# Narrow sums between wide products, and PSUM sums begun by transposes

## The diff under test

Three things change in TensorE's order; the other engines keep their programs. In block 5 the 16 key-norm products no longer stand ahead of the block, but go in ones and twos between the wide products of its second half. In block 32 the 16 products that sum the convolution's variance, so far behind its first half, are treated likewise, so that two group-norm steps now run ahead of them; the product that broadcasts the deviation moves from behind block 32 to behind the first half of block 33. The residual is put into PSUM by transposes, where it was by products with the identity.

```diff
@@ -415,12 +415,22 @@
                 for c in range(DC // 2):
                     mm3(o[:, :], wH[:, n % WSPL, c, :], wL[:, n % WSPL, c, :], hH[:, c, :], hL[:, c, :], c == 0, False)
 
-            def second_half(n):
+            def second_half(n, beside=None):
                 o = bank[6 + n % 2]
                 for c in range(DC // 2, DC):
-                    last = mm3(o[:, :], wH[:, n % WSPL, c, :], wL[:, n % WSPL, c, :], hH[:, c, :], hL[:, c, :],
-                               False, c == DC - 1)
+                    w, l = wH[:, n % WSPL, c, :], wL[:, n % WSPL, c, :]
+                    mm(o[:, :], w, hH[:, c, :], False, False)
+                    if beside:
+                        beside(4 * (c - DC // 2), 2)
+                    mm(o[:, :], w, hL[:, c, :], False, False)
+                    if beside:
+                        beside(4 * (c - DC // 2) + 2, 1)
+                    last = mm(o[:, :], l, hH[:, c, :], False, c == DC - 1)
+                    if beside and c < DC - 1:
+                        beside(4 * (c - DC // 2) + 3, 1)
                 last.then_inc(fill_sem(f"w{n}"), 1)
+                if beside:
+                    beside(15, 1)
 
             def whole(n):
                 first_half(n)
@@ -445,11 +455,15 @@
 
                 u = begin_unit("knorm")
                 pe.wait_ge(kk_squared, CB)
-                for t in range(TT):
-                    for i in range(CB):
+
+                def some(k0, n):
+                    for k in range(k0, k0 + n):
+                        t, i = divmod(k, CB)
                         last = mm(u[:, 0, t * HEADS:(t + 1) * HEADS], sqk[:, i, tile(t)], sel[:, i, :],
-                                  t == 0 and i == 0, t == TT - 1 and i == CB - 1)
-                last.then_inc(fill_sem("knorm"), 1)
+                                  k == 0, k == TT * CB - 1)
+                    if k == TT * CB - 1:
+                        last.then_inc(fill_sem("knorm"), 1)
+                return some
 
             def to_channels(o, col):
 
@@ -647,11 +661,14 @@
             def conv_square():
                 u = begin_unit("cvar")
                 pe.wait_ge(cy_sq, CB)
-                for t in range(TT):
-                    for i in range(CB):
-                        last = mm(u[:, 0, t:t + 1], csq[:, i, tile(t)], C(C_M512)[:, 0:1],
-                                  t == 0 and i == 0, t == TT - 1 and i == CB - 1)
-                last.then_inc(fill_sem("cvar"), 1)
+
+                def some(k0, n):
+                    for k in range(k0, k0 + n):
+                        t, i = divmod(k, CB)
+                        last = mm(u[:, 0, t:t + 1], csq[:, i, tile(t)], C(C_M512)[:, 0:1], k == 0, k == TT * CB - 1)
+                    if k == TT * CB - 1:
+                        last.then_inc(fill_sem("cvar"), 1)
+                return some
 
             def conv_back():
                 u = begin_unit("cdev")
@@ -665,8 +682,10 @@
             pe.wait_ge(s_small, 32)
             for n in range(W_CONV):
                 if n == 5:
-                    key_norms()
-                elif n == 6:
+                    first_half(n)
+                    second_half(n, key_norms())
+                    continue
+                if n == 6:
                     pe.wait_ge(lora_ready, 2)
                     low_rank(0)
                 elif n == 7:
@@ -751,14 +770,13 @@
             centre(2)
             first_half(32)
             state_out(3)
-            conv_square()
             group_square(2)
             centre(3)
-            second_half(32)
-            conv_back()
+            second_half(32, conv_square())
             group_back(2)
             group_square(3)
             first_half(33)
+            conv_back()
             group_back(3)
             second_half(33)
             whole(34)
@@ -875,8 +893,8 @@
             pe.wait_ge(wst_ready, 2 + 16 * WI)
             for t in range(DT):
                 for c in range(DC):
-                    last = mm(acc[t][:, c // 4, (c % 4) * P:(c % 4 + 1) * P], x1[:, c, tile(t)], C(C_ID),
-                              c % 4 == 0, False)
+                    last = pe.matmul(acc[t][:, c // 4, (c % 4) * P:(c % 4 + 1) * P], x1[:, c, tile(t)], C(C_ID),
+                                     start=c % 4 == 0, stop=False, is_transpose=True, skip_group_check=True)
             last.then_inc(acc_begun, 1)
             pe.sem_inc(unit_done, G)
```

## The computation

```python
proj = rmsnorm(x) @ w_in                       # conv, rwkv k/r/v, low-rank and gate columns
# convolution branch
y = depthwise_conv(glu)
var = mean(square(y - mean(y)))                # over 512 channels, one per token
yn = (y - mean) * rsqrt(var + LN_EPS) * ln_g + ln_b
# rwkv branch
kk = k * k_k
kk = kk / max(norm(kk, per head), 1e-12)       # one norm per token and head
...                                            # chunked recurrence, per-head group norm
x = x + (g_conv * A + g_rw * B) @ w_out
x = x + peer_ffn(rmsnorm(x))                   # product-key experts, summed onto x
```

## Where the time went without the edit

| what | value |
|---|---|
| median of 3 runs | 1779.4 us (1778.16 to 1780.64) |
| profiled execution | 1778.4 us span, 33786 instructions |
| TensorE busy | 1725.5 us, 97% |
| VectorE / ScalarE / GpSimd busy | 1404.1 / 749.0 / 679.6 us |
| granted TensorE clock, 62 to 80 us (block 5) | 0.91 of full |
| granted TensorE clock, 355 to 390 us (blocks 31 to 33) | 0.85 of full |
| granted TensorE clock, 960 to 1010 us (start of the expert sums) | 0.93 of full |
| products that put the residual into PSUM | 48 passes, from 965.90 to 971.28 us |

### Profiler output for the unedited kernel

One profiled execution on the slowest core, in us unless ns is written; L12 is line 12 of the kernel. 1 busy time (PEld: TensorE's weight loads), 2 busy tenths in 40 slices (PEclk: granted clock), 3 DMA queues, 4 the chain that ended last, 5 costly groups with the idle time before them and its releaser, 6 DMA issues.

```text
span 1778.4 us, 33786 instructions
## 1 busy us (share of the span) xinstructions
PE 1725.5 (97%) x12005; PEld 1525.9 (86%) x12005; DVE 1404.1 (79%) x2745; ACT 749.0 (42%) x1061; POOL 679.6 (38%) x554
## 2 busy tenths in 40 slices
PE   4999999999999999999999899999999999999998
PEld 2887888777888899999999788888888888888887
DVE  5377876845578899989996888888888878878886
ACT  4464544352332333367776333333333333333333
POOL 0000000002045466677885645445443444434540
PEclk9999999989999999999999999999999999999999
DMA  4221121127233255456666999999999999999982
GB/s 165 83 72 38 50 78 56 55 66 248 95 107 107 78 163 161 163 197 222 221 239 245 397 389 374 347 362 339 340 335 346 336 338 350 346 354 351 340 326 96
DMA packets 157856, 399.06 MB, mean 224 GB/s; under 512 B 12465, under 2 KB 78129, under 8 KB 155729
## 3 DMA queue, kind: packets, MB, share of 16 engines
q1 hardware_dynamic: 118064, 252.20, 40.6%
q0 software_dynamic: 39712, 145.77, 21.8%
HBM read 353.75 MB, written 44.04 MB: 224 GB/s over the span
## 4 chain that ended last, share of the span: by engine, by line
PE 64%; issue 6%; POOL 5%; DMA 1%; DVE 1%; ACT 0%; POOLq 0%; SPq 0%; DVEq 0%
PE unit L386 64%; POOL uL L2144 5%; DMA ring<-u_tab,idx 1%; DMA w_dram<-wst 0%; DMA sgw<-gate_dram 0%; DVE yo L2098 0%; POOL wL L2133 0%; DVE ring L2021 0%; DVE wL L1501 0%; DVE vL L2016 0%; ACT sqj L1031 0%; ACT wst L1031 0%; ACT wH L1031 0%; POOL ring L2172 0%; PE unit L843 0%
## 5 line engine op out<-in xcount | busy, mean ns | idle before, releaser
L386 PE MATMUL unit<-h2H,uH 128*128 128x384 f32 x1024 | 354.2, 346 | 6.7 <-POOL uL L2144 6.5
L386 PE MATMUL unit<-h2H,uL 128*128 128x384 f32 x1024 | 343.5, 335 | 0.0
L386 PE MATMUL unit<-h2L,uH 128*128 128x384 f32 x1024 | 343.0, 335 | 0.0
L2172 POOL DMA_INDIRECT ring<-u_tab,idx x128 | 202.2, 1580 | 227.5 <-DVE accs L2035 194.6
L386 PE MATMUL unit<-vH,aH 128*128 128x512 f32 x768 | 238.6, 392 | 5.5 <-DVE aL L2010 5.5
L386 PE MATMUL unit<-vL,aH 128*128 128x512 f32 x768 | 238.0, 391 | 0.0
L386 PE MATMUL unit<-vH,aL 128*128 128x512 f32 x768 | 237.8, 391 | 0.0
L2172 POOL DMA_INDIRECT ring<-v_tab,idx x128 | 152.0, 1187 | 198.4 <-DVE ring L2021 188.4
L386 PEld LDWEIGHTS unit<-h2H,uH 128*128 128x128 f32 x1024 | 192.7, 188 | 16.9 <-POOL uL L2144 13.6
L1031 ACT ACTIVATE ge<-unit 128x384 f32<-128x384 f32 x128 | 62.4, 488 | 339.6 <-PE unit L386 339.6
L386 PEld LDWEIGHTS unit<-h2L,uH 128*128 128x128 f32 x1024 | 192.7, 188 | 2.4
(11 more groups left out here) (304 smaller groups left out, 3332.9 us busy)
## 6 DMA issues: line engine op xcount, KB each, us to landing
uraw<-uT SPq DMA_DIRECT2D x128, 512.0 KB, 7.1
vraw<-v_tab SPq DMA_DIRECT2D x128, 512.0 KB, 8.5
wraw<-wall SPq DMA_DIRECT2D x68, 512.0 KB, 3.7
w_dram<-wst SPq DMA_DIRECT2D x12, 2048.0 KB, 6.7
wg<-w_dram SPq DMA_DIRECT2D x31, 768.0 KB, 9.3
g_dram<-ge SPq DMA_DIRECT2D x64, 192.0 KB, 1.9
gl<-g_dram SPq DMA_DIRECT2D x32, 384.0 KB, 10.8
gate_dram<-gst POOLq DMA_DIRECT2D x16, 256.0 KB, 2.5
```

The source lines that it names most:

```text
L386: return pe.matmul(out, lhsT, rhs, start=start, stop=stop, skip_group_check=True)
L2172: pool.indirect_dma_start(out=ring[k][:, :], out_offset=None, in_=(u_tab, v_tab)[half], in_offset=bass.IndirectOffsetOnAxis(ap=idx[:, SR * ...
```

## Measured

About level: a run takes 0.21% more time than it did.

The changed kernel takes 1782.14 us, median of 20 runs (1779.47 to 1785.76), against 1778.16 us, median of 20 runs of the kernel before; the ratio is 1.0021 with a 95% interval of 1.0015 to 1.0027, so 3.7 us longer (2.7 to 4.8; the medians themselves lie 4.0 us apart). The two profiled executions stand only 0.8 us apart, 1778.4 and 1779.2 us of span: single executions of either kernel differ by several microseconds, so the traces are compared stretch by stretch and the times by medians and ratios.

A forecast was written before the change was run, and what follows sets the result against it. TensorE, busy for 97% of the span, was taken to bound the kernel. 7.5 us lost less 6.3 us saved gave 1.2 us longer, 1780.6 us, with a range of 1776.4 to 1784.0 us.

The forecast's parts named there:

- 6.3 us saved by a higher clock in blocks 5 and 32: The forecast's total saving on TensorE: about 1.7 us in block 5 and 4.6 us in block 32.
- The narrow products of block 5: Key-norm passes between wide products still cost 0.11 us each; TensorE keeps its clock, about 1.7 us saved.
- the rival's saving of 1.9 us: Loads of narrow passes hide under wide products, saving 1.9 us more in each of blocks 5 and 32; chance of faster 0.12.
- The work up to the end of block 32: From variance sums to block 32's end, 13.06 us becomes about 8.4 us at full clock: 4.6 us saved.
- the three terms of the 8.4: Block 32 work at full clock: 32 passes 3.5 us, twelve wide products 2.7, two group steps 2.1.
- The late broadcast: Before the last group step, TensorE idles about 5 us for a PSUM unit VectorE empties, with 0.5 us more ahead.
- The lower clock behind that wait: Idle time before the last group step brings back the lower clock for about 2 us; 7.5 us lost in all.
- The transposes save nothing: In the expert stage, up to half of 5.4 us saved precedes a 5.53 us wait for gathered rows: no gain.
- The sum: Whole kernel: 7.5 us lost less 6.3 us saved, 1.2 us longer, 1780.6 us, within 0.2%; chance of same 0.72.
- The strongest way to the other side: Hidden loads save 1.9 us more in each block and the clock stays up behind the wait: 1775.5 us; faster 0.12.

## Afterwards

### Why the prediction was right on the cause and short on the size

The main cause of the measured loss is the place of one product: the broadcast of the convolution's deviation stands behind the first half of block 33, and TensorE then waits 5.12 us for VectorE ahead of the last group-norm step, with the lower clock behind the wait. Moved alone in the kernel before, this product made the kernel 7.5 us longer (ratio 1.0042, 1.0029 to 1.0055); put back to its old place in the changed kernel, with nothing else altered, it brought 1782.1 us to 1778.6 us.

What the prediction had wrong in size is, by the granted clocks of all executions, what the change gains from the clock. It had 6.3 us saved by a higher clock in blocks 5 and 32 and 2 us lost behind the wait, 4.3 us gained on balance. The mean granted clock was 0.9931 over 30 executions of the kernel before and 0.9936 over 20 of the changed one; over a span of 1778 us that is a gain of about 0.9 us (an estimate: the difference of the clocks times the span). The idle time of blocks 32 and 33 grew by 5.2 us (5.12 and 0.51 us in place of 0.39 us), and 5.2 less 0.9 is 4.3 us, within the measured 2.7 to 4.8.

Step by step:

- *The narrow products of block 5 cost as much between wide ones as in a row, and save about 1.7 us because the clock stays up.* Held. One group of three wide products and eight narrow passes takes 1.59 us, three wide ones alone 0.68, so a pass adds 0.114 us, where it cost 0.109 us in a row; the rival's saving of 1.9 us, by loads that hide under the wide products, did not come. From the start of these sums (in the changed kernel, of the block) to the low-rank product behind it, block 5 went from 10.75 to 9.06 us. The granted clock from 62 to 80 us was 1.00, where it had been 0.91, and block 5 changed alone gave 1.8 us (0.2 to 3.4) in the time. The Trainium skill, "TensorE: Matmul & The Clock Gate", section "LDWEIGHTS (loading the stationary operand)", has a load take its columns divided by 1.2 in ns, an estimate of 107 ns for 128 columns; the measured 0.11 us agrees with a pass that waits for its own load.
- *The work up to the end of block 32 needs 8.4 us at full clock and saves 4.6 us.* Held in the trace, 8.3 us for 13.06 (the three terms of the 8.4 add up to 8.3). Over many executions it did not come through: changing block 32 alone holds this saving and the 2 us lost behind the wait, by the prediction 2.6 us gained from the clock on balance, but the mean granted clock of eight executions was 0.9928 beside 0.9931, so no gain. That kernel took 6.2 us longer (4.1 to 8.2), little more than the 5.2 us of added idle time.
- *The late broadcast makes TensorE wait about 5 us, for the PSUM unit that group 2 had filled, with 0.5 us ahead of it.* Held: 5.12 us, ended by the last product of group 2 on VectorE, as the order of VectorE's queue pointed to, and 0.51 us ahead of it for the unit that ScalarE empties.
- *The lower clock behind that wait costs 2 us.* This term was too small. The two parts of the last group step took 2.08 and 1.98 us where they had taken 1.05 and 1.09, and the first five wide products behind them 2.14 us where they had taken 1.26: 2.8 us, at a granted clock of 0.50. From the end of block 32 to the second half of block 33 the changed kernel needs 16.5 us, the kernel before 9.1 us; with 0.9 us of slow products behind it that is a loss of 8.2 us, where the prediction had 7.5.
- *The transposes save nothing.* Held: alone they gave 1.0002 (0.9992 to 1.0011), and the idle time ahead of the gathered rows grew by what they saved.
- *The sum: 1.2 us longer, within 0.2%.* Too little: 3.7 us (2.7 to 4.8), just past the 0.2%. In the two profiled executions the stretch from the last recurrence product ahead of block 32 to the first product behind block 35 loses 3.45 us and block 5 wins 1.69 us, which leaves 1.8 us; so the two traces alone, with every term as measured in them, do not give the measured size. One execution is one draw of the clock: in three executions with the old order of block 32 that stretch took 37.30, 37.28 and 35.67 us, in two with the new one 40.75 and 41.15 us. But the old order of block 5 varies as well, 10.75, 12.32, 12.32 and 10.74 us against 9.06 us three times, which moves the sum the other way, so the spread of these two stretches does not explain the rest. In which stretches the other executions lose the clock again is not shown.
- *The strongest way to the other side, 1775.5 us.* Its own terms (two times 1.9 us more saved, and 2 us not lost) give 1774.8 us, below the stated range as well; none of them came true.

Timed apart, block 5 gives -1.8 us, block 32 +6.2 us and the transposes no measurable difference, together some 4.4 us, which agrees with the 3.7 us of the whole within the intervals. With the broadcast back in its old place and the rest as changed, the stretch of blocks 32 to 35 was 5.7 us shorter than in the changed kernel, but the time only 3.5 us. The two traces show gains lost again behind it: 1.0 us in a longer wait for gate rows that a DMA brings, 1.6 us in slow products behind that wait, 0.8 us at the wait for gathered rows in the expert sums and 0.8 us after that. How much of this other executions repeat was not measured.

### What to carry to other kernels

Before a product is moved later in an in-order queue, write down who reads its result, what else stands behind that reader in the reader's own queue, and which PSUM unit the next step of the first queue will ask for; here the answer was the same unit, and the wait could be read from the program and two rows before any run. Idle time of TensorE cost more than its length here: to 5.12 us of waiting came 2.8 us of time lost to the lower clock. A gain that consists of lower-clock time avoided should be taken from the granted clock of many executions, since one profile shows only one draw of it: here one trace showed 4.8 us saved up to the end of block 32 and 2.8 us lost behind it, while with block 32 alone changed the mean clock of eight executions was no higher than before.

### What the runs showed of the hardware

The clock's cost differs between executions of the same instructions. Four executions with the old order of block 5 took 10.75, 12.32, 12.32 and 10.74 us from the key-norm sums to the low-rank product, at granted clocks of 0.91, 0.81, 0.81 and 0.91 from 62 to 80 us. In one of the 12.32 us executions only the residual's transposes, far behind, had been changed, and still the clock fell earlier and twelve wide products started 0.42 us or more apart in place of eight. With the sums between wide products, three executions took 9.06 us each, at 1.00. The Trainium skill, "TensorE: Matmul & The Clock Gate", section "What's actually happening", says that the number of slow products differs between runs of one kernel, with the phase of the clock gate at the kernel's start. These executions agree that the number differs; that it is the phase, they do not show.

A float32 transpose of 128 x 128 goes through TensorE in one pass, where the product with the identity takes two: 24 passes in 2.84 us, start to start 0.108 us, against 48 passes in 5.62 us. The wide products right behind the 24 transposes soon started 0.17 us apart again, the distance of the same products ahead of them, and the granted clock was 1.00 from 967 to 975 us: it did not fall there.
